# Eight-core hybrid decoder layer: VectorE's gate pieces behind the tasks of the positions ahead, and the mean spread in two products

### What is the reference?

```python
ada = c @ w_ada + b_ada                                  # (1, 6144)
shift, scale, gate = jnp.split(ada, 3, axis=-1)
h = layer_norm(x) * (1 + scale) + shift                  # (1024, 2048), float32
proj = h @ w_in                                          # fq fk fv flog | sq sk sv | g_fox g_swa | m_fox m_swa
o_fox = forgetting_attention(fq, fk, fv, flog, b_f)      # 8 heads of 128, causal, softmax with a decay
o_swa = sliding_window_attention(sq, sk, sv, sinks)      # 16 query heads of 64, 4 kv heads, window 128
y_fox = (o_fox * silu(g_fox)) @ w_br_fox
y_swa = (o_swa * silu(g_swa)) @ w_br_swa
merged = sigmoid(m_fox) * y_fox + sigmoid(m_swa) * y_swa
z = ALPHA * x + gate * (merged @ w_out)
out = layer_norm(z) * ln_g + ln_b
```

### What was edited?

In the opening, the mean is no longer summed to a small 128x8 tile, copied and spread by eight narrow products for TensorE: two products of 128x512 go from the partial sums (`mean_part`) straight to the spread mean, and ScalarE and VectorE copy one half each. The first adaLN row (`ada(0)`) moves ahead of the spread of the inverse deviation `r8`, and VectorE's `open_low(0)` and `modulation(0)` move ahead of its copy of that spread. In the middle, `low_order` leaves every split where it was and moves both gate pieces behind a unit to the unit's own position in VectorE's list: behind the tasks of the two positions ahead of the unit, instead of before them.

```diff
+def low_order():
+
+    by_position = [[] for _ in ITEMS]
+    for p, ahead in enumerate(SPLIT_AT):
+        for q in ahead:
+            unit = q
+            while ITEMS[unit][0] == "gate":
+                unit -= 1
+            by_position[unit if unit < q else p].append(q)
+    return [sorted(items) for items in by_position]
...
 # ScalarE
                 act.wait_ge(S["mean_spread"], 1)
-                nc.scalar.copy(mean_b[:], U[:, 2:4, :].rearrange("p a t -> p (a t)")).then_inc(S["mean_ready"], 1)
+                nc.scalar.copy(mean_b[:, 0:HALF], U[:, 2, :]).then_inc(S["mean_ready"], 1)
+                row_copy(0)
                 act.wait_ge(S["r_spread"], 1)
                 nc.scalar.copy(stat_b[:, 0:HALF], U[:, 0, :]).then_inc(S["r_ready"], 1)
-                row_copy(0)
...
 # VectorE
-                dve.wait_ge(S["mean_ready"], 1)
+                dve.wait_ge(S["mean_spread"], 2)
+                nc.vector.tensor_copy(mean_b[:, HALF:], U[:, 3, :]).then_inc(S["mean_ready"], 1)
+                dve.wait_ge(S["mean_ready"], 2)
                 recentred(0)
+                open_low(0)
+                modulation(0)
                 dve.wait_ge(S["r_spread"], 1)
                 nc.vector.tensor_copy(stat_b[:, HALF:], U[:, 1, :]).then_inc(S["r_ready"], 1)
-                open_low(0)
-                modulation(0)
                 dve.wait_ge(S["r_ready"], 2)
                 scaled(0)
...
+                low_at = low_order()
                 for p, after in enumerate(tasks_of("vector")):
 
                     if p < TAIL + AHEAD + 3:
-                        for q in SPLIT_AT[p]:
+                        for q in low_at[p]:
                             (gate_sum if ITEMS[q][0] == "gate" else split_lo)(q)
...
 # TensorE
-                pe.wait_ge(S["mean_small"], 1)
+                for a in range(2):
+                    mm(U[:, 2 + a, :], spare[:, a * P:(a + 1) * P], mean_part, start=True, stop=True
+                       ).then_inc(S["mean_spread"], 1)
+                pe.wait_ge(L["small"], 80)
                 pe.wait_ge(S["ident_ready"], 1)
-                spread(mean8, 2).then_inc(S["mean_spread"], 1)
+                ada(0)
                 pe.wait_ge(S["r_small"], 1)
                 spread(r8, 0).then_inc(S["r_spread"], 1)
-                pe.wait_ge(L["small"], 80)
-                ada(0)
                 row_fold(0)
```

### Where does the old version spend its time?

How to read it: one execution, slowest core, us unless ns; L and a number is a source line. 1 busy time by engine, 2 the same in 40 slices (tenths; PEclk the granted TensorE clock), 3 DMA queues, 4 the chain that set the end, 5 groups by cost and what they waited for, 6 DMA issues and landing times.

```text
span 879.4 us, 14031 instructions; the slowest of 8 cores (871.8 to 879.4 us)
## 1 busy us (share of the span) xinstructions
PE 819.4 (93%) x4204; PEld 631.9 (72%) x4204; DVE 555.4 (63%) x863; ACT 402.1 (46%) x692; POOL 9.6 (1%) x30
## 2 busy tenths in 40 slices
PE   5789999998999999998999999989999999999893
PEld 1366666676789987876787788867787777777672
DVE  4565555486563566665666666655667556578997
ACT  4532222335463454445454544444444445467772
POOL 1000000000000000000000000000000000000000
PEclk9999999999999999999999999999999999999998
DMA  7999985344464466765657666756676655999992
GB/s 245 319 332 329 330 309 198 122 145 143 152 196 145 145 203 195 227 200 183 209 195 238 195 215 204 250 167 215 199 225 206 197 180 169 323 333 322 334 324 76
DMA packets 52208, 195.56 MB, mean 222 GB/s; under 512 B 6172, under 2 KB 8860, under 8 KB 49832
## 3 DMA queue, kind: packets, MB, share of 16 engines
q1 hardware_dynamic: 43376, 181.42, 63.8%
q10 hardware_dynamic: 8760, 13.25, 4.6%
HBM read 188.88 MB, written 5.77 MB: 221 GB/s over the span
## 4 chain that ended last, share of the span: by engine, by line
PE 66%; DMA 12%; DVE 10%; issue 5%; ACT 4%; SPq 1%; ACTq 1%; DVEq 0%
PE units L1314 31%; DMA w_raw<-w_main 9%; PE own_bank L1303 6%; PE own_bank L1305 5%; PE own_bank L1304 5%; DVE w_lo L940 4%; PE turn_bank L1328 3%; DMA x_raw<-x_turned 3%; ACT w_hi L627 2%; PE own_bank L1314 2%; PE score_banks L1314 1%; PE score_banks L1298 1%; DVE late_r L940 1%; PE units L1303 1%; PE units L1305 1%
## 5 line engine op out<-in xcount | busy, mean ns | idle before, releaser
L940 DVE TENSOR_TENSOR w_lo<-w_raw,w_hi 128x512 fp32r<-128x512 f32 x341 | 226.4, 689 | 174.9 <-ACT w_hi L627 173.2
L627 ACT CAST w_hi<-w_raw 128x512 fp32r<-128x512 f32 x341 | 202.4, 620 | 215.6 <-DMA w_raw<-w_main 93.2
L1314 PE MATMUL units<-h_hi,w_hi 128*128 128x512 f32 x480 | 155.1, 404 | 6.0 <-DVE w_lo L940 5.3
L1314 PE MATMUL units<-h_lo,w_hi 128*128 128x512 f32 x480 | 150.9, 395 | 0.0
L1314 PE MATMUL units<-h_hi,w_lo 128*128 128x512 f32 x480 | 150.7, 395 | 0.0
L1303 PE MATMUL own_bank<-w_hi,h_hi 128*128 128x512 f32 (+1 forms) x288 | 115.6, 401 | 13.7 <-DVE w_lo L940 13.1
L1305 PE MATMUL own_bank<-w_hi,h_lo 128*128 128x512 f32 (+1 forms) x288 | 111.4, 387 | 0.0
L1304 PE MATMUL own_bank<-w_lo,h_hi 128*128 128x512 f32 (+1 forms) x288 | 111.3, 386 | 0.0
L1314 PEld LDWEIGHTS units<-h_lo,w_hi 128*128 128x128 f32 x480 | 90.1, 188 | 22.0
L1314 PEld LDWEIGHTS units<-h_hi,w_lo 128*128 128x128 f32 x480 | 90.1, 188 | 22.0
L1314 PEld LDWEIGHTS units<-h_hi,w_hi 128*128 128x128 f32 x480 | 86.3, 188 | 25.7 <-issue 8.5
(11 more groups left out here) (287 smaller groups left out, 1057.2 us busy)
## 6 DMA issues: line engine op xcount, KB each, us to landing
w_raw<-w_main SPq DMA_DIRECT2D x211, 512.0 KB, 4.6
late_f<-w_main SPq DMA_DIRECT2D x47, 512.0 KB, 13.2
ada_ring<-w_ada_tiles SPq DMA_DIRECT2D x11, 2048.0 KB, 21.7
ada_more<-w_ada_tiles SPq DMA_DIRECT2D x5, 2048.0 KB, 24.9
x_raw<-x_turned SPq DMA_DIRECT2D x7, 1024.0 KB, 18.9
staged<-staging ACTq DMA_DIRECT2D x18, 256.0 KB, 2.5
w_raw<-w_start SPq DMA_DIRECT2D x8, 384.0 KB, 24.8
swa_raw<-staged ACTq DMA_DIRECT2D x16, 128.0 KB, 6.1
```

Source lines behind the costliest of these rows:

```text
L627: nc.scalar.copy(slot_hi[w_slot(w)], raw).then_inc(S["piece_hi"], 1)
L940: tt(slot_lo[w_slot(w)], raw, slot_hi[w_slot(w)].bitcast(F32), ALU.subtract).then_inc(S["piece_lo"], 1)
L1314: last = mm(banks[a], w, h[:, k, halves[a]], start=(k == 0 and part == 0), stop=(stop and part == 2))
```

### How long did it take before?

| | before |
|---|---|
| time, median of 3 runs | 887.04 us (882.8 to 898.38) |
| time of the profiled execution | 881.64 us |
| span of its slowest core | 879.4 us (cores: 871.8 to 879.4) |
| mean granted TensorE clock by core | 0.985 to 0.989 |
| TensorE busy | 819.4 us, 93% |
| VectorE busy | 555.4 us, 63% |
| ScalarE busy | 402.1 us, 46% |
| DMA | 195.56 MB, 222 GB/s over the span |
| gate pieces on VectorE (lines 1141 and 1144) | the 60 of line 1144 take 45.0 us, from 326.0 to 676.5 us |

### What happened to the run time?

Run time went up by 2.2%.

The changed kernel takes 905.75 us (902.23 to 918.07), the kernel before 885.18 us on the same chip: a ratio of 1.0216 (95% interval 1.0177 to 1.0255), so it is slower by 2.2%. The span of the profiled execution's slowest core went from 879.4 to 903.3 us. VectorE's work and the bytes are the same (VectorE is busy for 555.4 us in both, the DMA moves 195.56 MB in both). TensorE's busy time rose from 819.4 to 828.2 us; the larger part of what grew is waiting.

What follows compares the result with a forecast made beforehand. The prediction took TensorE to bound the kernel in both changed places, with only its idle time to win: 1.5 us (opening) + 6.5 us (middle) = 8 us, from 887 to 879 us, range 869 to 888 us.

Steps and rivals of the forecast that it cites:

- 1.5 us gained in the opening: Opening: cheaper mean spread and r's spread ending almost 2 us earlier, less VectorE's later copy; counted 1.5 us.
- 6.5 us in the middle: Middle, 320 to 685 us: TensorE's 14.2 us of waits for VectorE's low parts cap the gain; about 6.5 us counted.
- the late release of the buffers: Middle: gate pieces hold ring buffers until the unit runs, next loads go out some 3 us later; 16 us lost, 895 us.
- which engine has room: Middle: moved behind the tasks, gate pieces run beside a unit of 24 products, where VectorE has room.
- the very gate piece that the prediction looked at: Middle, before sliding-window scores: holds VectorE for 1.51 us of load wait and 0.75 us of work; TensorE later stands 2.19 us.
- four such places: Middle: four sliding-window score steps with gate pieces in front, giving up to 4 x 2.2 = 8.8 us.
- the two 128x512 products that spread the mean: Opening: should take about 1 us, an estimate, where TensorE spent 2.73 us on the mean's spread.
- The first adaLN row ahead of r's spread: Opening: the 1.93 us row fills the time while r is worked out; the fold follows almost 2 us earlier.
- VectorE's copy of r's spread: Opening: moves behind the modulation and takes back part of the almost 2 us gained at the fold.
- the tail shifts by what the middle gains or loses: Tail: bound by its loads, starts earlier by as much as the middle gains, about 6.5 us.

Runs made afterwards that it cites:

- the two omissions: Both four-buffer kernels left out the gate's bias and kept one half of g_fox's gate for both halves; 869.65 us (old order), 871.09 us (changed kernel).

### Why was the prediction wrong?

**The cause of the outcome.** The kernel got 2.2% slower because VectorE reads the gate pieces later, and a gate piece holds half of one of only three load buffers until it is read. The next load into that buffer goes out later (4.7 us later, against the unit's start, at one unit of head 6), so ScalarE's waits for loads rose from 73.7 to 114.5 us in the stage of the gate pieces, and TensorE stood in front of the fourth, fifth and sixth own pieces behind the units, those whose loads take over the buffers of gate pieces. That stage of 32 units grew by 19.4 us, 0.6 us a unit. The new order with the old opening was 2.1% slower by itself (ratio 1.0208, 1.0178 to 1.0237). Two other edits tell the buffer from VectorE's order. With only the release of those buffers delayed and every compute engine's program as before, the kernel was 2.7% slower (ratio 1.0271, 1.0243 to 1.0299). With one more buffer the loss was gone: 869.65 us with the old order, 871.09 us with the new one, though VectorE reads the gate pieces as late there.

**The step that failed.** The prediction's sum, 1.5 us gained in the opening and 6.5 us in the middle, put the late release of the buffers at nothing. The prediction asked which engine has room, and there it was nearly right: with a fourth buffer the units took 184.9 us with the gate pieces beside them, against 182.9 us. The buffer under a gate piece was left out of the sum as a resource of its own. The prediction did name the late release as the way to a slower time, with 0.5 us for each of 32 units and 16 us in all, 895 us for the kernel; its range ended at 888 us all the same, and a time over 2% slower got a chance of 0.03, without a number for the slack that the loads had. Measured were 22.4 us in front of the fourth to sixth own pieces, 0.7 us a unit, with 4.1 us gained in front of the second, 1.8 us lost in front of the first, and smaller terms elsewhere. The trace of the kernel before had signs that the slack was small: ScalarE already stood 73.7 us for loads between 322 and 682 us, and VectorE stood 1.51 us for the load of the very gate piece that the prediction looked at.

**The gain in the middle was mostly not there.** The prediction took from the trace that a gate piece ahead of the sliding-window scores makes TensorE stand about 2.2 us in front of a later own piece, counted up to 8.8 us for four such places, and put 6.5 us into the sum. With the gate pieces behind the tasks, the step from the first own piece to the second did fall at these four places, from 9.1 to 5.0 us in sum. But TensorE came later to the first own piece, 24.4 against 23.1 us from the unit's start, which leaves 2.8 us of gain. With a fourth buffer the same stretch took 29.4 us in the old order and 29.1 us in the new one, and 29.4 us is what the new order took with three. So the old order had as much of a gain there from one more buffer, with the two omissions that made room for it, as from moving the gate pieces.

**The opening gained nothing.** The prediction took about 1 us for the two 128x512 products that spread the mean, without a row that has their time, and counted a gain of 1.5 us. In the trace of the kernel before, float32r products of that shape last 0.39 to 0.40 us each, but these are plain float32. They took 1.96 us on a core with a granted clock of 1.00 from 40 to 44 us, as much as the narrow ones that they replace (2.03 us at the same clock), and 3.76 us on one with 0.50. The Trainium skill, page "FP8 and Floating Point Precision", section "TensorE Precision Notes", says that true FP32 goes through the array in four passes. The trace agrees: float32r products of this shape follow each other every 0.23 us at the full clock, four times that would be 0.92 us by estimate, and 1.84 us at the 1.2 GHz level; each float32 product took 0.98 us at a granted clock of 1.00 and 1.88 us at 0.50. The first adaLN row ahead of r's spread did bring the fold forward, by 0.65 us on two cores with a mean granted clock of 0.79. The prediction said that VectorE's copy of r's spread, now behind the modulation, takes part of the gain back; it took all of it, as the way from the modulation to the scaled chunk grew from 0.28 to 1.05 us. The changed opening alone gave a ratio of 1.0011 (0.9989 to 1.0033).

**The tail handed the loss on.** From the first unit of head 7 to the end both kernels take the same time (medians of the cores, 193.5 and 193.3 us), so what was lost in the middle stayed lost. That part of the prediction, that the tail shifts by what the middle gains or loses, held.

### What carries over to other kernels?

Before work on a loaded piece is moved to a later place, ask what its buffer is wanted for next: the cost is not that engine's time but the later start of the load that takes over the buffer, and it shows one ring's length further on. If the engine that reads the loads already waits for them, take it as a sign that the ring has little slack. Reading a piece early, even in front of urgent work, was the cheaper order here as long as there were three buffers. A delay of the release alone and one more buffer are the two edits that tell this apart from a crowded engine.

### What did the runs show of the hardware?

A plain float32 product of 128x512 took 0.98 us at a granted clock of 1.00 and 1.88 us at 0.50, the 1.2 GHz level, where one float32r product lasts 0.39 to 0.40 us at the full clock. The lower clock came with the old opening too: the mean granted clock from 40 to 48 us was below 0.9 on four of eight cores in the kernel before and on six in the changed one. Durations of TensorE in this stretch compare only between cores with the same granted clock.
